# The gate columns of the first modulation as VectorE sums, five columns per pair of slabs

**Profiler page.** The page is one execution under the profiler, slowest core; times in us unless marked ns, Lnnn a source line. Parts: engine busy times, 40 slices in busy tenths (PEclk is TensorE's granted clock), DMA queues, the critical chain, the costliest instruction groups (busy, mean ns, idle before and its releaser), DMA issues. The chain is left out here.

```text
span 3417.2 us, 51854 instructions
## 1 busy us (share of the span) xinstructions
PE 3177.6 (93%) x19337; PEld 2949.3 (86%) x19337; DVE 1889.6 (55%) x2852; ACT 1062.3 (31%) x1961; POOL 942.6 (28%) x673
## 2 busy tenths in 40 slices
PE   5999988999799999999999988989799999999996
PEld 2999978999568999999998776767689999999994
DVE  3999966566233645555456754434336545545555
ACT  1222223444213522222222643333326222222224
POOL 0322215555032422222222212010124322222222
PEclk8999999999779999999999999999999999999998
DMA  4444641110211111111111020000211111111111
GB/s 202 168 167 162 214 146 38 33 38 19 99 57 37 34 47 43 43 46 46 43 43 43 26 72 25 32 26 26 77 37 35 46 48 44 43 43 49 43 37 52
DMA packets 83909, 216.12 MB, mean 63 GB/s; under 512 B 9224, under 2 KB 40712, under 8 KB 82640
## 3 DMA queue, kind: packets, MB, share of 16 engines
q1 hardware_dynamic: 32928, 122.84, 10.4%
q10 hardware_dynamic: 50864, 91.67, 8.1%
HBM read 185.78 MB, written 28.71 MB: 63 GB/s over the span
## 5 line engine op out<-in xcount | busy, mean ns | idle before, releaser
L338 PE MATMUL PS<-HH,WH 128*128 128x354 f32 (+1 forms) x3528 | 1161.4, 329 | 80.3 <-issue 23.2
L342 PE MATMUL PS<-HH,WL 128*128 128x354 f32 (+1 forms) x3528 | 1152.9, 327 | 0.0
L341 PE MATMUL PS<-HL,WH 128*128 128x354 f32 (+1 forms) x3528 | 1152.2, 327 | 0.0
L334 POOL TENSOR_TENSOR WL<-RAW,WH 128x1024 fp32r<-128x1024 f32 x193 | 508.4, 2634 | 1116.1 <-ACT WH L329 1116.1
L338 PEld LDWEIGHTS PS<-HH,WH 128*128 128x128 f32 x3528 | 672.1, 190 | 96.9 <-issue 81.4
L341 PEld LDWEIGHTS PS<-HL,WH 128*128 128x128 f32 x3528 | 672.4, 191 | 2.2
L342 PEld LDWEIGHTS PS<-HH,WL 128*128 128x128 f32 x3528 | 670.6, 190 | 0.0
L1702 DVE SCALAR_TENSOR_TENSOR X<-PS,ADA,X 128x354 f32<-128x354 f32 (+1 forms) x704 | 329.6, 490 | 437.5 <-PE PS L342 436.8
L329 ACT ACTIVATE WH<-RAW 128x1024 fp32r<-128x1024 f32 x199 | 211.0, 1060 | 553.4 <-PE PS L338 553.1
L338 PE MATMUL PS<-FH,WH 128*128 128x354 f32 (+1 forms) x960 | 326.0, 340 | 9.9 <-DVE X L1702 9.8
L1677 DVE SCALAR_TENSOR_TENSOR CF<-UF,PSF,CF 128x1060 f32<-128x1060 f32 x176 | 333.7, 1952 | 0.0
(11 more groups left out here) (289 smaller groups left out, 4063.5 us busy)
## 6 DMA issues: line engine op xcount, KB each, us to landing
RAW<-ws SPq DMA_DIRECT2D x199, 512.0 KB, 3.2
ADR<-wada ACTq DMA_DIRECT2D x72, 512.0 KB, 4.9
scr<-V ACTq DMA_DIRECT2D x32, 530.0 KB, 3.5
AD<-wada SPq DMA_DIRECT2D x4, 2048.0 KB, 23.7
X<-xT SPq DMA_DIRECT2D x1, 4240.0 KB, 17.0
ZL<-scr ACTq DMA_DIRECT2D x8, 530.0 KB, 3.3
scr<-OH ACTq DMA_DIRECT2D x8, 530.0 KB, 2.7
KF<-scr ACTq DMA_DIRECT2D x8, 512.0 KB, 3.9
```

What stands on the lines that cost most here:

```text
L334: e.tensor_tensor(WL[u][:, :], RAW[:, u, :], WH[u][:, :].bitcast(fp32), ALU.subtract).then_inc(lo_done, 1)
L338: mm = e.matmul(out, WH[w][:, c:c + 128], mh, start=first, stop=False)
L341: e.matmul(out, WH[w][:, c:c + 128], ml, start=False, stop=False)
L342: return e.matmul(out, WL[w][:, c:c + 128], mh, start=False, stop=last)
```

**Old kernel.**

| what | value |
| --- | --- |
| time, median of 3 | 3417.93 us (3416.96 to 3420.98) |
| profiled execution, its own time | 3419.38 us |
| its span | 3417.2 us |
| TensorE busy over the span | 3177.6 us (93%) |
| VectorE busy over the span | 1889.6 us (55%) |
| 160 to 240 us (q, k, v slabs): matmuls, VectorE busy | 475, 75.66 us |
| 400 to 440 us (z slabs): matmuls, VectorE busy | 249, 38.60 us |
| 920 to 1000 us (gate stage and on): matmuls, granted clock | 199, 0.72 |

**Task.**

```python
def ada_terms(c, w, b):                 # w: 1024 x 3072, four of them
    m = jax.nn.silu(c) @ w + b
    shift, scale, gate = jnp.split(m, 3, axis=-1)

hin = x * (1.0 + scale) + shift
proj = hin @ w_in                       # q, k, v: 24 slabs of 128 columns, z: 8 slabs
qkv, new_hist = causal_dwconv(qkv, conv_hist, conv_w)   # 4 taps
...
out = (rms_norm(o) * silu(z)) @ w_out
x = layer_norm(ALPHA * x + (1.0 + gate) * out, ...)     # the first use of the first gate
```

**Modification.** The gate columns of the first sub-layer join the columns that VectorE sums during the projection: 80 columns instead of 72, two in the even and three in the odd slab of every pair, for all 32 slabs. The four functions that made them in the gate stage go, with their buffers and 4 MB of loads there; the five column buffers and the neighbours move in memory.

```diff
-        def act_ada_gate_load(a):
-            for j in range(2):
-                a.dma_start(ADG[j][:, :, :], wada0[:, 4 + j, :, :]).then_inc(ada0_ld[j], 16)
-
-        def pe_ada_gate(e):
-            for j in range(2):
-                e.wait_ge(ada0_ld[j], 32)
-                for k in range(KB):
-                    mm = e.matmul(PS[0:2, j, :], SC[:, k, :], ADG[j][:, k, :], start=(k == 0), stop=(k == KB - 1))
-                mm.then_inc(ada0_row, 1)
...
-        def ada_of(n, z):
-
-            return (3 * n - QKVB, 3) if z else (2 * n, 2)
+        def ada_of(i, u):
+
+            return 5 * i + 2 * u, 2 + u
...
+        def load_ada(e, i, u):
+
+            m, k = ada_of(i, u)
             for q in range(k):
-
-                need(e, ada_used, m - 2 if z else 2 * (n - 2) + q + 1)
-                e.dma_start(ADR[:, 3 * u + q, :], wada[ds(m + q, 1), :, :].rearrange("a p n -> p (a n)")).then_inc(ada_ld[3 * u + q], 16)
+                need(e, ada_used, m + q - 4)
+                e.dma_start(ADR[:, 2 * u + q, :], wada[ds(m + q, 1), :, :].rearrange("a p n -> p (a n)")).then_inc(ada_ld[2 * u + q], 16)
...
                     .then_inc(vec_ch if j < GC - 1 else conv_done, 1)
-                    vec_ada_sums(v, n, u, i, False)
+                    vec_ada_sums(v, u, i)
             with v.Fori(QKVB // 2, (QKVB + ZB) // 2) as i:
                 for u in range(2):
-                    vec_ada_sums(v, 2 * i + u, u, i, True)
+                    vec_ada_sums(v, u, i)
...
             a.wait_ge(out_done, OUTS_G)
             a.dma_start(ROWS[:, :, :], rows).then_inc(c_ld, 16)
-            act_ada_gate_load(a)
...
-            pe_ada_gate(e)
...
-            vec_ada_gate(v)
```

More of the change, by code:

```diff
@@ L167, in phase_memory @@
             return out
-        TB, ADR, U0, U1, CV0, CV1, V0, V1, TAIL, PST = phase_memory(FREE, [
-            ("TB", [128, KB, CW], fp32), ("ADR", [128, 6, SLAB], fp32),
+        TB, = phase_memory(FREE, [("TB", [128, KB, CW], fp32)])
+        TAIL, PST, ADR, APAD, U0, U1, CV0, CV1, V0, V1 = phase_memory(FREE + 8 * D, [
+            ("TAIL", [128, QKVB, 2, 3], fp32), ("PST", [128, 2, GPW], fp32), ("ADR", [128, 6, SLAB], fp32), ("APAD", [128, 784], fp32),
             ("U0", [128, GAP + T], fp32), ("U1", [128, GAP + T], fp32),
             ("CV0", [128, T], fp32), ("CV1", [128, T], fp32),
-            ("V0", [128, T], fp32), ("V1", [128, T], fp32),
-            ("TAIL", [128, QKVB, 2, 3], fp32), ("PST", [128, 2, GPW], fp32)])
+            ("V0", [128, T], fp32), ("V1", [128, T], fp32)])
         CB, = phase_memory(FREE, [("CB", [128, 2, D], fp32)])
@@ L202, in build @@
             ("RS8", [8, T], fp32), ("ROWS", [8, 8, 128], fp32)])
-        ADG0, ADG1, ADGS = phase_memory(FREE + r32(4 * 7 * T) + 4096 + 32, [
-            ("ADG0", [128, KB, 512], fp32), ("ADG1", [128, KB, 512], fp32), ("ADGS", [2, D], fp32)])
-        ADG = [ADG0, ADG1]
         LN_AT = FREE + 4 * KB * CW
@@ L274, in build @@
         ada0_row, ada0_sb = sem("ada0_row"), sem("ada0_sb")
-        ada_ld = [sem(f"ada_ld{n}") for n in range(6)]
+        ada_ld = [sem(f"ada_ld{n}") for n in range(5)]
         ada0_ps, cb_ld, cb_rdy, ada_ch, ada_sum = sem("ada0_ps"), sem("cb_ld"), sem("cb_rdy"), sem("ada_ch"), sem("ada_sum")
@@ L293, in build @@
             "sqc_rdy", "ss_ps", "rs_rdy", "rb_ps", "og_rdy", "oh_rdy", "ol_rdy", "rb_ev"))
-        ln_g, sum_rdy, mean_ps, cen_rdy, lsq_rdy, var_ps, std_rdy, nrl_rdy, x_rdy = (sem(n) for n in (
-            "ln_g", "sum_rdy", "mean_ps", "cen_rdy", "lsq_rdy", "var_ps", "std_rdy", "nrl_rdy", "x_rdy"))
+        sum_rdy, mean_ps, cen_rdy, lsq_rdy, var_ps, std_rdy, nrl_rdy, x_rdy = (sem(n) for n in (
+            "sum_rdy", "mean_ps", "cen_rdy", "lsq_rdy", "var_ps", "std_rdy", "nrl_rdy", "x_rdy"))
         psf_rdy, uf_ev, cf_ch, cf_rdy, sil_rdy, ft_rdy, fh_rdy, fl_rdy, dn_ps, dn_ev, tlf_rdy = (sem(n) for n in (
@@ L682, in vec_ada @@
             v.wait_ge(ada_done, 2)
-        def act_ada_gate_load(a):
-            for j in range(2):
-                a.dma_start(ADG[j][:, :, :], wada0[:, 4 + j, :, :]).then_inc(ada0_ld[j], 16)
-        def pe_ada_gate(e):
-            for j in range(2):
-                e.wait_ge(ada0_ld[j], 32)
-                for k in range(KB):
-                    mm = e.matmul(PS[0:2, j, :], SC[:, k, :], ADG[j][:, k, :], start=(k == 0), stop=(k == KB - 1))
-                mm.then_inc(ada0_row, 1)
[L694 to L712, removed]
         def vec_ada_constants(v, s, e):
             v.tensor_scalar(ADA[:, s:e, KB:2 * KB, :], ADA[:, s:e, KB:2 * KB, :], 1.0, 1.0 / ALPHA, ALU.add, ALU.mult).then_inc(ada_done, 1)
-            v.tensor_scalar(ADA[:, s:e, 2 * KB:, :], ADA[:, s:e, 2 * KB:, :], 1.0, None, ALU.add).then_inc(ada_done, 1)
+            v.tensor_scalar(ADA[:, :, 2 * KB:, :], ADA[:, :, 2 * KB:, :], 1.0, None, ALU.add).then_inc(ada_done, 1)
             v.wait_ge(ada_done, 4)
@@ L730, in build, with vec_ada_sums @@
         ADA_LGB = 10
-        def ada_of(n, z):
-            return (3 * n - QKVB, 3) if z else (2 * n, 2)
-        def load_ada(e, n, u, z):
-            m, k = ada_of(n, z)
+        def ada_of(i, u):
+            return 5 * i + 2 * u, 2 + u
+        def load_ada(e, i, u):
+            m, k = ada_of(i, u)
             for q in range(k):
-                need(e, ada_used, m - 2 if z else 2 * (n - 2) + q + 1)
-                e.dma_start(ADR[:, 3 * u + q, :], wada[ds(m + q, 1), :, :].rearrange("a p n -> p (a n)")).then_inc(ada_ld[3 * u + q], 16)
-        def vec_ada_sums(v, n, u, i, z):
-            m, k = ada_of(n, z)
+                need(e, ada_used, m + q - 4)
+                e.dma_start(ADR[:, 2 * u + q, :], wada[ds(m + q, 1), :, :].rearrange("a p n -> p (a n)")).then_inc(ada_ld[2 * u + q], 16)
+        def vec_ada_sums(v, u, i):
+            m, k = ada_of(i, u)
             for q in range(k):
-                need(v, ada_ld[3 * u + q], 16 * (i - QKVB // 2) + 16 if q == 2 else 16 * i + 16)
+                need(v, ada_ld[2 * u + q], 16 * i + 16)
                 need(v, cb_rdy, 1)
@@ L755, in vec_ada_sums @@
                         need(v, ada_used, m + q)
-                    ins = v.tensor_tensor_reduce(out=PS[:, B_ADA:B_ADA + 2, :].rearrange("p b c -> p (b c)"), in0=ADR[:, 3 * u + q, :], in1=CB[:, st, :],
+                    ins = v.tensor_tensor_reduce(out=PS[:, B_ADA:B_ADA + 2, :].rearrange("p b c -> p (b c)"), in0=ADR[:, 2 * u + q, :], in1=CB[:, st, :],
                                                  scale=1.0, scalar=0.0, op0=ALU.mult, op1=ALU.add, accum_out=ACC[:, u, q, st:st + 1])
@@ L759, in vec_ada_sums @@
             need(v, ada_used, m + k)
-            v.tensor_tensor(ADA[:, :, :, :].rearrange("p s m c -> p (s m) c")[:, ds(m + ADAM, k), :], ACC[:, u, 0:k, :],
-                            PAR[:, ds(m + P_ADAB + ADAM, k)].unsqueeze(2).to_broadcast([128, k, 2]), ALU.add).then_inc(ada_sum, 1)
+            v.tensor_tensor(ADA[:, :, :, :].rearrange("p s m c -> p (s m) c")[:, ds(m + 2 * KB, k), :], ACC[:, u, 0:k, :],
+                            PAR[:, ds(m + P_ADAB + 2 * KB, k)].unsqueeze(2).to_broadcast([128, k, 2]), ALU.add).then_inc(ada_sum, 1)
         def tb(hs, ch):
@@ L1372, in act_gate @@
             a.activation(HH[:, HEADS - 1, :], OG[:, (HEADS - 1) % 2, :], ACT.Copy).then_inc(oh_rdy, 1)
-            act_ada_gate(a)
         def pe_gate(e):
@@ L2423, in body @@
                     n = 2 * i + u
-                    load_ada(act, n, u, z)
+                    load_ada(act, i, u)
                     for ch, (c0, cw) in enumerate(CHS):
@@ L2664, in pack @@
     put(S_MO, cols(A["mla_w_out"][0]))
-    wada0 = np.ascontiguousarray(A["ada_w"][0].reshape(KB, 128, 6, 512).transpose(1, 2, 0, 3))
-    wada = np.ascontiguousarray(A["ada_w"][1:].transpose(0, 2, 1)).reshape((NSUB - 1) * ADAM, 128, D)
+    wada0 = np.ascontiguousarray(A["ada_w"][0][:, :2 * D].reshape(KB, 128, 4, 512).transpose(1, 2, 0, 3))
+    wada = np.ascontiguousarray(A["ada_w"].transpose(0, 2, 1)).reshape(NSUB * ADAM, 128, D)[2 * KB:]
     par = np.zeros((128, NPAR), np.float32)
```

**After the run.** The kernel now needs 0.7% more time.

After the change the kernel takes 3442.11 us (median of 4, 3439.87 to 3442.79); the kernel before, on the same chip, 3417.82 us. The ratio is 1.007, with a 95% interval of 1.0057 to 1.0083: 24 us slower. The two profiled spans are 3417.2 and 3440.7 us, 23.5 us apart.

The account below looks back on a forecast made before the run. The prediction took VectorE to bound the q, k and v slabs: 3417.9 + 24 for third columns - 4 from the gate stage, near 3437 us. It predicted 3436 us, 3420 to 3449 in 8 of 10 cases.

Parts of the forecast that it names:

- VectorE is the limit there, TensorE waits.: In the q, k, v slabs VectorE sets the pace at 12.8 us per slab; TensorE needs 11.6 us and waits.
- A column costs 2.7 us of VectorE, 32 us in all.: In every second of the 24 q, k, v slabs a third column adds 2.7 us; twelve add 32 us on VectorE.
- Part comes back: In q, k, v slabs GpSimd's split runs beside third-column sums unharmed, returning 0.5 to 1 us per pair; net +24 us.
- The z slabs give nothing.: The z slabs lose four columns, but TensorE is full there, so nothing is gained.
- The gate stage gives about 4 us: Before the next projection 16.4 us of TensorE work go; at most 6.9 us return, about 4 at a lower clock.
- The sum.: Whole kernel: 3417.9 + 24 - 4, put near 3437 us, then predicted as 3436 us.
- The rival, in which the split escapes all VectorE work: In q, k, v slabs, 4 us saved per pair against 2.7 added; projection 15 us shorter, 3398 us; faster: chance 0.08.

**Why the forecast held, and which of its steps did not.**

The forecast was 3436 us, and the kernel took 3442.1, 24.3 more than before. The main cause: VectorE sets the pace of the 24 q, k and v slabs, and the change gives it twelve more columns there, one in every second slab. A pair of slabs went from 25.5 to 28.0 us, and the stretch from the first to the last convolution, which holds eleven of the twelve, from 293.7 to 322.5 us, +28.8. With the third columns' sums left out and their loads kept, the kernel took 3410.1 us; with the sums kept and the loads left out, 3443.4 us, against 3442.1 for the full change and 3416.4 for the kernel before, run beside these two.

- *VectorE is the limit there, TensorE waits.* Right, and for a reason that the forecast had only half: GpSimd's split of the next weights makes the limit. With that split cut to 8 elements per partition, TensorE ran full (989 matmuls in 160 us) in both kernels, and the changed one took 3396.2 us against 3401.3 for the kernel before. VectorE's work alone, 24.0 us for a pair with the third column, was near enough to the 23.3 of a pair at TensorE's pace that the projection ended within 0.4 us of the same time.
- *A column costs 2.7 us of VectorE, 32 us in all.* Right for the column: one started 2.64 us after another in the trace before (210.69 and 213.33 us). But the sums stand behind a slab's convolution, so the twelfth third column falls behind the last convolution, and eleven of them, 29 us, lie where VectorE sets the pace.
- *Part comes back, as GpSimd's split of the weights would run beside the sums, which it doesn't hold up: 0.5 to 1 us per pair, so +24 us.* This step failed. The sums are held up as well: one that started during the split took 3.24 us instead of 1.23. The other slab's wait moved, as forecast, from the first product (2.69 to 0.77 us) to the next ones (4.04 to 6.00). One VectorE instruction per slab still pays about 2.0 us, whichever starts first behind the split. A pair grew by 2.5 us, so less than 0.2 us of a column's 2.64 came back, and the term measured +28.8 instead of +24. The trace before had no proof for the assumption: near a split in the z slabs a sum had started ahead of it, and the small addition that came next waited (2.03 us instead of 0.16).
- *The z slabs give nothing.* Right: from the last convolution to the projection's end 98.3 us instead of 97.7.
- *The gate stage gives about 4 us: 6.9 at most, less a start at a lower clock after 10 us of idling.* Right in size: the output projection could begin 6.6 us earlier behind the last head's low part, lost about 2 to the clock, and its first update came 4.5 us earlier. The first matmuls after TensorE's 10.76 us of idle time stepped by 0.30 us, about twice the 0.16 of full speed, so the lower of its two levels, 1.2 instead of 2.4 GHz; the granted clock was 0.50 in 1014 to 1018 us. That idle time didn't lower it, though: it was 0.50 already in 980 to 1000 us. In the kernel before it was 0.50 in 940 to 974 us as well and 1.00 from 980 us on, after TensorE had begun the gate's 16.4 us of matmuls without a pause. The change took those matmuls away, and with them the work during which the clock had risen.
- *The sum.* Its terms, 3417.9 + 24 - 4, make 3438 us, and the forecast wrote 3437 and then 3436. With the measured terms, +28.8 and -4.5, it makes 3442.2; the small differences elsewhere (+1.3, +0.7, -1.0 and -1.8 us) nearly cancel, of which the forecast said nothing beyond the z slabs.
- *The rival, in which the split escapes all VectorE work and the time falls to 3398 us.* It didn't come about, as sums and products were both held up. Its condition was tried in another way: with the split nearly taken away the changed kernel took 3396.2 us.

The Trainium skill, "SBUF — State Buffer", sections "Who interferes with whom" and "Summary: rules for kernel authors", states that a VectorE instruction with two SBUF inputs contends with a GpSimd instruction that reads SBUF, that the one which issues second is blocked until the first has finished, and that issue order, not shape, decides who waits. The traces agree: the sum reads two buffers and took 3.24 us behind the split, and the split took 3.01 us instead of 2.4 where a sum was already running. By that rule the failed step would have been sized as no relief at all: the full price of the third columns, 29 us for the eleven, where 28.8 were measured.

**What to carry to other kernels.**

Ahead of moving work to an engine for its low average load (here 55% over the span), read its busy share in the stage that receives it: here it was 75 of 80 us, and 28.8 of the 29 us given to it came out at the end of the stretch. When VectorE and GpSimd share a stage, look for VectorE instructions that are longer while one of GpSimd's runs, and count that wait (here 2 us) once per step; here the change moved it from one instruction to another and didn't remove it. And ask what would be the limit next: a wait of 2 us per slab decided whether the same change cost 24 us or, with GpSimd's split of the weights cut to 8 elements in both kernels, gained 5.

**What the runs showed of the hardware beyond what was expected.**

The wait behind GpSimd's split of a weight is nearly the same whoever pays it: 1.92 us on a product of one buffer and a scalar per partition, 1.96 on the next products, 2.01 on a sum, 1.87 on an addition of 6 elements per partition that takes 0.16 alone. It is shorter where VectorE comes later: with the third columns' sums left out, a first product that began 0.62 us into the split waited 1.57 us, where one that began 0.25 us into it had waited 1.92. The reverse also shows: with the split cut to 8 elements, that split takes 0.20 us at the least and 1.10 us where a VectorE product was running, and GpSimd's copy of 3 elements takes 0.18 or 1.27.

TensorE's granted clock fell where its waits grew: 0.91 in 240 to 320 us after the change, 1.00 before, with the longest wait for a weight 3.5 us instead of 1.4. VectorE, which sets the pace there, waited for a copy out of PSUM ahead of only one of its 24 first products, 2.1 us, so no further cost of the lower clock shows in this stretch.
